# A trunk of macaron FFNs on eight cores: the first activations loaded by whole channel tiles, and the first norm's sums kept open together

**Profiler page.** How to read it: one execution, slowest core, us unless ns; L and a number is a source line. 1 busy time by engine, 2 the same in 40 slices (tenths; PEclk the granted TensorE clock), 3 DMA queues, 4 the chain that set the end, 5 groups by cost and what they waited for, 6 DMA issues and landing times.

```text
span 3291.7 us, 62718 instructions; the slowest of 8 cores (3288.3 to 3291.7 us)
## 1 busy us (share of the span) xinstructions
PE 3267.0 (99%) x21644; PEld 2079.9 (63%) x21644; DVE 1860.7 (57%) x4083; ACT 725.7 (22%) x1356; POOL 443.7 (13%) x523
## 2 busy tenths in 40 slices
PE   8999999999999999999999999999999999999998
PEld 6666666666666666666666666666666666666665
DVE  7767677756677656443454445344757444444445
ACT  3222313223222333111211122111221211131113
POOL 0001300003200022000200011000221200020000
PEclk9999999999999999999999999999999999999999
DMA  8765678764677643454444344444444444355443
GB/s 183 150 104 88 119 149 137 124 115 71 122 135 119 111 75 65 71 86 71 71 73 75 67 71 78 71 71 73 69 73 74 73 73 68 68 103 100 73 74 89
DMA packets 197024, 302.90 MB, mean 92 GB/s; under 512 B 97520, under 2 KB 134000, under 8 KB 196720
## 3 DMA queue, kind: packets, MB, share of 16 engines
q0 software_dynamic: 62640, 227.08, 43.3%
q1 hardware_dynamic: 132448, 69.58, 8.6%
q10 hardware_dynamic: 1632, 2.23, 0.3%
HBM read 497.92 MB, written 30.06 MB: 160 GB/s over the span
## 4 chain that ended last, share of the span: by engine, by line
PE 96%; POOL 1%; DMA 1%; DVE 1%; issue 1%; ACT 0%; SPq 0%; ACTq 0%; DVEq 0%; POOLq 0%
PE ps L798 65%; PE ps L884 27%; PE ps L1029 2%; POOL sb_rstd L701 1%; DMA sb_x<-xT 1%; DVE sb_xn L1403 0%; PE ps L854 0%; DMA sb_wlast<-wpc 0%; PE ps L973 0%; PE ps L986 0%; PE ps L950 0%; PE ps L787 0%; DVE sb_x L1390 0%; POOL sb_ssum L701 0%; PE ps L774 0%
## 5 line engine op out<-in xcount | busy, mean ns | idle before, releaser
L798 PE MATMUL ps<-sb_xn,sb_wbf 128*128 128x408 bf16 (+1 forms) x14208 | 2211.1, 317 | 1.1 <-ACT sb_tmp L1182 0.6
L798 PEld LDWEIGHTS ps<-sb_xn,sb_wbf 128*128 128x128 bf16 x14208 | 1383.4, 98 | 791.7 <-issue 4.8
L1429 DVE TENSOR_TENSOR sb_hid<-ps,sb_tmp 128x408 bf16<-128x408 f32 (+1 forms) x768 | 409.5, 535 | 1134.7 <-PE ps L798 996.5
L884 PE MATMUL ps<-sb_hid,sb_wbf 128*128 128x408 bf16 (+1 forms) x6048 | 940.3, 317 | 2.3 <-DVE sb_x L1439 2.1
L1439 DVE SCALAR_TENSOR_TENSOR sb_x<-ps,sb_x 128x408 f32<-128x408 f32 (+1 forms) x1536 | 765.5, 532 | 137.3 <-PE ps L884 83.7
L1182 ACT ACTIVATE sb_tmp<-ps 128x408 f32<-128x408 f32 (+1 forms) x768 | 359.7, 473 | 2101.4 <-PE ps L798 2087.4
L884 PEld LDWEIGHTS ps<-sb_hid,sb_wbf 128*128 128x128 bf16 x6048 | 590.8, 98 | 341.3 <-issue 5.7
L683 POOL DMA_DIRECT2D sb_wbf<-wpc x430 | 231.5, 540 | 2735.6 <-PE ps L798 1891.3
L701 POOL TENSOR_TENSOR sb_rstd<-sb_rstd,sb_sq 128x1088 f32<-128x1088 f32 x72 | 179.9, 2499 | 50.7 <-ACT sb_sq L1110 44.1
L1403 DVE SCALAR_TENSOR_TENSOR sb_xn<-sb_x,sb_small,sb_rstd 128x408 bf16<-128x408 f32 (+1 forms) x264 | 144.3, 589 | 0.0
L1110 ACT ACTIVATE sb_sq<-sb_x 128x1088 f32<-128x1088 f32 x84 | 92.6, 1107 | 97.7 <-POOL sb_rstd L701 53.0
(11 more groups left out here) (179 smaller groups left out, 904.0 us busy)
## 6 DMA issues: line engine op xcount, KB each, us to landing
sb_wbf<-wpc POOLq DMA_DIRECT2D x430, 512.0 KB, 7.1
sb_cs<-w_cs SPq DMA_DIRECT2D x20, 408.0 KB, 7.0
sb_x<-xT SPq DMA_DIRECT2D x8, 544.0 KB, 16.1
w_xs<-sb_xn SPq DMA_DIRECT2D x16, 272.0 KB, 5.7
sb_U<-w_xs SPq DMA_DIRECT2D x128, 34.0 KB, 4.1
sb_xn<-w_ys SPq DMA_DIRECT2D x128, 34.0 KB, 6.5
yT<-sb_x SPq DMA_DIRECT2D x8, 544.0 KB, 9.1
sb_mc<-w_mc SPq DMA_DIRECT2D x20, 216.0 KB, 5.8
```

Of the source, the lines that this page charges most:

```text
L798: mm = T.matmul(self.bank(g)[:, 0:nsz], w[:, k, :], self.xn[:, h, k, n0:n0 + nsz], start=(k == 0), stop=(k == KT - 1))
L884: mm = T.matmul(self.bank(g)[:, 0:nsz], wv[kk // 2][:, kk % 2, m * 128:(m + 1) * 128], self.hid[:, kk, n0:n0 + nsz], start=(kk == 0), stop ...
L1429: V.tensor_tensor(self.hid[:, j, n0:n0 + nsz], self.bank(self.g[("up", f, c, h, j, n)])[:, 0:nsz], self.tmp[u % 4][:, 0:nsz], ALU.mult).th ...
```

**Old kernel.**

| what | before |
|---|---|
| median time | 3293.1 us |
| the profiled execution's own time | 3292.88 us |
| its span on the slowest core | 3291.7 us |
| TensorE busy | 3267.0 us, 99% of the span |
| VectorE busy | 1860.7 us, 57% |
| ScalarE busy | 725.7 us, 22% |
| GpSimd busy | 443.7 us, 13% |
| TensorE's share of the chain that ended last | 96% |
| median landing of a weight piece (512 KB) | 7.1 us after its issue |

**Reference program.**

```python
def _rmsnorm(x, g):
    xf = x.astype(jnp.float32)
    y = xf * lax.rsqrt(jnp.mean(xf * xf, axis=-1, keepdims=True) + EPS) * g.astype(jnp.float32)
    return y.astype(x.dtype)

def _ffn_half(x, g, w_gu, w_down):
    h = _rmsnorm(x, g)
    gate, up = jnp.split(h @ w_gu, 2, axis=-1)
    return (jax.nn.silu(gate) * up) @ w_down
...
        for i in range(DEPTH):
            x = x + 0.5 * _ffn_half(x, norm_g[i, 0], ffn_w_gate_up[i, 0], ffn_w_down[i, 0])
            h = _rmsnorm(x, norm_g[i, 1])
            j = i // N_MIXERS
            if i % N_MIXERS == 0:
                m, r, im = _s5_mixer(h, s_re[j], s_im[j], ssm_lam_re[j], ssm_lam_im[j], ssm_log_dt[j],
...
            else:
                m, b = _conv_mixer(h, buf[j], conv_w_in[j], conv_w[j], conv_w_out[j])
                new_buf.append(b)
            x = x + m.astype(x.dtype)
            x = x + 0.5 * _ffn_half(x, norm_g[i, 2], ffn_w_gate_up[i, 1], ffn_w_down[i, 1])
        y = _rmsnorm(x, final_norm_g)
```

**Change tried.** The first half of x is loaded as eight DMAs of a whole channel tile, 128 rows of 1088 columns, in place of twelve by chunk of columns and pair of tiles. ScalarE squares one tile at a time over all columns, and TensorE adds it to three sums that are open at once in three PSUM banks; Ln and Exp follow for the three chunks when the last tile is in. GpSimd asks for the first weight piece after two tiles, for the second after five, and for the third after eight. In the first FFN chunk, units run by (piece, chunk of columns) in the order of `FIRSTSEQ`, and VectorE normalises the last chunk of columns behind the second unit. The angles, their sines and their stores move to later slots, and the second half of x is asked for by ScalarE in slots 46 to 49 in place of SyncE. The diff is cut to its core.

```diff
@@ -39,7 +39,10 @@
 NCST = NB + 16
 NPIECEW = 4 * 48 + 24
 ANGB = [(0, 3), (3, 5), (5, 7), (7, 9), (9, 11)]
-ANGS = [2, 5, 8, 11, 14]
+ANGS = [5, 9, 14, 21, 30]
+ANGD = {4: 2, 6: 3, 8: 4, 10: 5, 13: 6, 17: 7, 20: 8, 25: 9, 29: 10}
+FIRST = (0, 0, 0)
+FIRSTSEQ = [(0, 0), (1, 0), (0, 1), (1, 1), (2, 0), (2, 1), (0, 2), (1, 2), (2, 2), (3, 0), (3, 1), (3, 2)]
 NORMS = [(0, 0), (0, 1), (1, 0), (2, 0), (1, 1), (2, 1), (3, 0), (3, 1), (4, 0), (4, 1), (5, 0), (5, 1), (6, 0), (6, 1)]
 FFNS = ([(0, c, 0) for c in range(8)] + [(0, c, 1) for c in range(8)] + [(1, c, 0) for c in range(8)]
         + [(1, c, 1) for c in range(8)] + [(2, c, 0) for c in range(8)] + [(2, c, 1) for c in range(8)]
...
@@ -463,6 +467,11 @@
         return self.bg[name] + 1
 
     @staticmethod
+    def units(f, c, h):
+
+        return FIRSTSEQ if (f, c, h) == FIRST else [(j, n) for j in range(4) for n in range(3)]
+
+    @staticmethod
     def downs(f, c, h):
 
         return LASTDOWN if (f, c, h) == LAST else DOWN
...
@@ -499,28 +508,18 @@
     def sp(self):
         E = self.nc.sync
         xa = self.d_xT[0].rearrange("(k p) n -> p k n", p=128)
-        xb = self.d_xT[1].rearrange("(k p) n -> p k n", p=128)
         E.dma_start(out=self.lam[:].rearrange("p a b -> p (a b)"), in_=self.d_lam).then_inc(self.ld_lam, 16)
         E.dma_start(out=self.small[:], in_=self.d_small).then_inc(self.ld_small, 16)
-        for n, (n0, nsz) in enumerate(PC):
-            for i in (0, 2):
-                E.dma_start(out=self.x[:, 0, 2 * i:2 * i + 2, n0:n0 + nsz],
-                            in_=xa[:, 2 * i:2 * i + 2, n0:n0 + nsz]).then_inc(self.ld_xa[4 * n + i], 16)
-        for i in range(12):
-            E.wait_ge(self.ld_xa[i], 16)
+        for ct in range(0, KT, 2):
+            E.dma_start(out=self.x[:, 0, ct, :], in_=xa[:, ct, :]).then_inc(self.ld_xa[ct], 16)
+        for ct in range(KT):
+            E.wait_ge(self.ld_xa[ct], 16)
         self.sp_cb(0)
         self.sp_b(0)
         E.dma_start(out=self.si["re"][:].rearrange("p a b -> p (a b)"), in_=self.d_s0_re).then_inc(self.ld_s0, 16)
         E.dma_start(out=self.si["im"][:].rearrange("p a b -> p (a b)"), in_=self.d_s0_im).then_inc(self.ld_s0, 16)
-        for i, (b0, b1) in enumerate(ANGB):
-            E.wait_ge(self.a_ang, 3 * i + 3)
-            for b in range(b0, b1):
-                q0, nq = pairs_of(b)
-                E.dma_start(out=self.w_cs[b][:, :, 0:nq * NB],
-                            in_=self.ctab[:, :, q0:q0 + nq, :].rearrange("p a b c -> p a (b c)")).then_inc(self.st_cs, 16)
-        E.wait_ge(self.st_cs, 16 * NBLK)
-        for ct in range(KT):
-            E.dma_start(out=self.x[:, 1, ct, :], in_=xb[:, ct, :]).then_inc(self.ld_xb[ct], 16)
+        for i in range(4):
+            self.sp_angles(i)
         self.sp_prep()
         self.sp_s5(0)
         self.sp_s5(1)
...
@@ -546,9 +545,20 @@
                 E.dma_start(out=yh[:, ct:ct + 2, n0:n0 + nsz], in_=self.x[:, 1, ct:ct + 2, n0:n0 + nsz]).then_inc(self.st_out, 16)
         E.wait_ge(self.st_out, 16 * (6 + KT + 12))
 
+    def sp_angles(self, i):
+
+        E = self.nc.sync
+        E.wait_ge(self.a_ang, 3 * i + 3)
+        for b in range(*ANGB[i]):
+            q0, nq = pairs_of(b)
+            E.dma_start(out=self.w_cs[b][:, :, 0:nq * NB],
+                        in_=self.ctab[:, :, q0:q0 + nq, :].rearrange("p a b c -> p a (b c)")).then_inc(self.st_cs, 16)
+
     def sp_prep(self):
         E = self.nc.sync
         for it in range(5):
+            if it == 1:
+                self.sp_angles(4)
             if it > 0:
                 if it < 4:
                     self.sp_b(it)
...
@@ -668,12 +678,8 @@
         G = self.nc.gpsimd
         n = len(self.piece_src)
         for p in range(n):
-            if p == 0:
-                for i in range(2):
-                    G.wait_ge(self.ld_xa[i], 16)
-            if p == 1:
-                for i in range(2, 12):
-                    G.wait_ge(self.ld_xa[i], 16)
+            for ct in (range(0, 2), range(2, 5), range(5, KT))[p] if p < 3 else ():
+                G.wait_ge(self.ld_xa[ct], 16)
             if NWBF <= p < n - 2:
                 G.wait_ge(self.pe_grp, self.piece_end[p - NWBF])
             if p >= n - 2:
...
@@ -750,18 +755,18 @@
         for i in range(56):
             T.matmul(self.bank(self.g[("norm", 0, 0, 0)])[:, 0:128], self.onesr[:], self.onesr[:], start=True, stop=True)
 
-    def pe_start(self, n):
+    def pe_start(self):
 
         T = self.nc.tensor
-        nsz = PC[n][1]
-        g = self.g[("norm", 0, 0, n)]
-        self.open(g)
-        for i in range(4):
-            T.wait_ge(self.a_sqs, 4 * n + i + 1)
-            for k in range(2):
-                mm = T.matmul(self.bank(g)[:, 0:nsz], self.onesr[:], self.sqs[:, (4 * n + i) % 5, k * nsz:(k + 1) * nsz],
-                              start=(i == 0 and k == 0), stop=(i == 3 and k == 1))
-            mm.then_inc(self.pe_grp if i == 3 else self.pe_sqs, 1)
+        for m in range(KT):
+            T.wait_ge(self.a_sqs, m + 1)
+            for n, (n0, nsz) in enumerate(PC):
+                mm = T.matmul(self.bank(self.g[("norm", 0, 0, n)])[:, 0:nsz], self.onesr[:], self.sqs[:, m % 4, n0:n0 + nsz],
+                              start=(m == 0), stop=(m == KT - 1))
+                if m == KT - 1:
+                    mm.then_inc(self.pe_grp, 1)
+            if m < KT - 1:
+                mm.then_inc(self.pe_sqs, 1)
 
     def pe_last(self, n):
 
...
@@ -859,17 +864,17 @@
         if (f, c, h) == LAST:
             return self.pe_ffn_last()
         T = self.nc.tensor
-        start = (f, c, h) == (0, 0, 0)
+        start = (f, c, h) == FIRST
         if c == 0 and not start:
             self.wait_norm((0, 2, 3, 5)[f], h)
-        for j in range(4):
+        for i, (j, n) in enumerate(self.units(f, c, h)):
             P = self.piece[("gu", f, c, h, j)]
-            self.wait_piece(P)
+            if n == 0:
+                self.wait_piece(P)
             wv = self.wbf[P % NWBF][:, :].rearrange("p (h k c) -> p h k c", h=2, k=KT)
-            for n in range(3):
-                self.pe_acc(self.g[("gate", f, c, h, j, n)], wv[:, 0], h, n, start and j == 0)
-                self.pe_acc(self.g[("up", f, c, h, j, n)], wv[:, 1], h, n)
-                self.pe_slot(*self.slot_of(f, c, h, j * 3 + n))
+            self.pe_acc(self.g[("gate", f, c, h, j, n)], wv[:, 0], h, n, start and j == 0)
+            self.pe_acc(self.g[("up", f, c, h, j, n)], wv[:, 1], h, n)
+            self.pe_slot(*self.slot_of(f, c, h, i))
         P = self.piece[("dn", f, c, h, 0)]
         self.wait_piece(P)
         self.wait_piece(P + 1)
...
@@ -1072,26 +1069,20 @@
             for c in range(8):
                 self.act_ffn(3, c, h)
 
-    def act_start(self, n):
+    def act_start(self):
 
         A = self.nc.scalar
-        n0, nsz = PC[n]
-        for i in range(4):
-            e = 4 * n + i
-            A.wait_ge(self.ld_xa[e], 16)
-            if e >= 5:
-                pn, pi = divmod(e - 5, 4)
-                if pi == 3:
-                    A.wait_ge(self.pe_grp, self.done("norm", 0, 0, pn))
-                else:
-                    A.wait_ge(self.pe_sqs, 3 * pn + pi + 1)
-            A.activation(self.sqs[:, e % 5, 0:2 * nsz].rearrange("p (a b) -> p a b", a=2),
-                         self.x[:, 0, 2 * i:2 * i + 2, n0:n0 + nsz], AF.Square).then_inc(self.a_sqs, 1)
-        A.wait_ge(self.pe_grp, self.done("norm", 0, 0, n))
-        A.activation(self.rstd[:, n0:n0 + nsz], self.bank(self.g[("norm", 0, 0, n)])[:, 0:nsz], AF.Ln,
-                     bias=EPS, scale=1.0 / D).then_inc(self.a_ln, 1)
-        A.wait_ge(self.a_ln, n + 1)
-        A.activation(self.rstd[:, n0:n0 + nsz], self.rstd[:, n0:n0 + nsz], AF.Exp, scale=-0.5).then_inc(self.a_rs, 1)
+        for m in range(KT):
+            A.wait_ge(self.ld_xa[m], 16)
+            if m >= 4:
+                A.wait_ge(self.pe_sqs, m - 3)
+            A.activation(self.sqs[:, m % 4, :], self.x[:, 0, m, :], AF.Square).then_inc(self.a_sqs, 1)
+        for n, (n0, nsz) in enumerate(PC):
+            A.wait_ge(self.pe_grp, self.done("norm", 0, 0, n))
+            A.activation(self.rstd[:, n0:n0 + nsz], self.bank(self.g[("norm", 0, 0, n)])[:, 0:nsz], AF.Ln,
+                         bias=EPS, scale=1.0 / D).then_inc(self.a_ln, 1)
+            A.wait_ge(self.a_ln, n + 1)
+            A.activation(self.rstd[:, n0:n0 + nsz], self.rstd[:, n0:n0 + nsz], AF.Exp, scale=-0.5).then_inc(self.a_rs, 1)
 
     def act_square(self, k, h, m):
 
...
@@ -1204,6 +1194,18 @@
                 A.wait_ge(self.ld_xb[m], 16)
                 self.act_square(0, 1, m)
         self.act_norm(0, 1, s - 82)
+        if s == ANGS[0]:
+            T = self.s5s
+            A.wait_ge(self.d_c, 5)
+            A.activation(T["sn"][:], T["u"][:], AF.Sin).then_inc(self.a_c, 1)
+            A.activation(T["au"][:], T["u"][:], AF.Abs).then_inc(self.a_c, 1)
+            A.wait_ge(self.a_c, 5)
```

(51 more changed lines are left out.)

**Estimate beforehand.** TensorE, busy for 99% of the span, was the bound, so only the start could give time back. The first group, ending at 32.3 us (33.4 with a second square) against 33.36, gave a likeliest one us: 3291.9 us, range 3288.5 to 3295.0.

**Outcome.** The kernel now needs 0.57% more time.

The changed kernel takes 3308.8 us in the median of ten runs, against 3293.0 us for the kernel before: 1.0057 times as long, with a 95% interval of 1.0042 to 1.0073. It is slower by about 16 us, and by 14.4 us between the two profiled executions. (Executions in which one or both dies ran at a lowered clock stay in the medians but are left out of the ratios, here and in the experiments; six of the others lie between 3307.23 and 3309.04 us, and one at 3332.93 pulls the ratio up.)

The account below looks back on a forecast made before the run.

Parts of the forecast that it names:

- The failed step: After the start: moving the angles and the second x off the start costs nothing there; no later stall seen.
- the interleaved units: First FFN chunk, after the first group of matmuls: they let VectorE stay ahead, so no later stall.
- The term that was worked out from the rows: Start of the FFN: the first eight matmuls end near T + 7.8, T being the landing of the last x tile.
- the first group of matmuls: Start of the FFN: its first eight matmuls, paced by eight normalisations of 4.52 us together.
- the worse case: Norm at the start: the last two tiles of x land together, and the first group ends at 33.4 us.
- The early weight pieces: Load of x: a 512 KB piece costs x 2 to 4 us; x held to 27 us could give 3295.6 us.
- the likeliest 24.5: Load of x: landing T of the last tile, in us, expected between 22.5 and 27.
- the second square of 1.1 us: Norm at the start: ScalarE squares two tiles after T if the last two land together, adding 1.1 us.
- the forecast's own sum: From T: square 1.1 us, matmul 0.45, Ln and Exp 0.51, normalisations 4.52; with handovers near T + 7.8.

**Why the prediction was wrong.**

The forecast was 3291.9 us, within 3288.5 to 3295.0; the changed kernel took 3308.8.

**The main cause.** The loss comes mostly from the load of the second half of x. It used to be asked for by SyncE at about 95 us; the change asks for it between 199 and 222 us, where the stores of the S5 tables are under way. With the four tiles asked for last in flight, the issuing of one store takes 12.94 us in place of 4.13, and it lands 17.8 us after its issue began in place of 11.8. ScalarE, which may refill a staging buffer only when that store has landed, waits 12.8 us where it waited 6.8. Its SiLUs stand behind that wait, so TensorE stops for 5.5 us on the slowest core (4.9 to 6.5 on the eight) and works 2.2 us longer at half clock afterwards; 1.0 us was lost just ahead of it. With this one load moved eight slots earlier the changed kernel took 3298.94 us instead of 3308.8. With this one load moved into the late slots, the kernel before rose from 3293.2 to about 3302 us. That is shown from both sides.

**The failed step.** The prediction said that moving the angles and the second half of x off the start costs nothing there, and that no later stall was in sight. The load of x alone brought 5.1 to 5.5 us of stall, 2.2 us at half clock and 1.0 us more. It looked for the price at the place that the work left and not at the place where it was put. The trace of the kernel before had the warning: ScalarE already waited 6.8 us for this store, a wait that cost nothing only because TensorE had that much work in hand. More traffic on top of it was therefore a risk that had to be priced.

**The same step failed for the angles.** In their later slots VectorE's angles held up ScalarE's sines (3.5 us ahead of the first down projection, 4.5 ahead of the second). The SiLU that VectorE needs stood behind the sines, and TensorE waited 4.8 us in the first two down projections; by the third FFN chunk 5.4 us were lost. The prediction counted on the interleaved units to let VectorE stay ahead. They bring three units of 272 columns together, with the angles of two slots among them, but that is so in the first chunk alone, and they are not the cause: with the interleaving kept and the angles spread to other slots, these waits were gone and the kernel took 3304.52 us.

**What was right, and what was luck.** The term that was worked out from the rows had the sign right: the first group of matmuls was forecast to end near 32.3 us, or 33.4 in the worse case, against 33.36 before; the weight load that stood at 33.36 (the tenth, which the prediction counted as the ninth) is at 32.47 now. The early weight pieces did not hold x back: GpSimd was past the last tile at 23.7 us instead of 26.2. That 32.47 lies so near to 32.3 is luck. The last tile landed at 23.1 us, 1.4 us sooner than the likeliest 24.5, and the second square of 1.1 us came after all, because ScalarE takes the tiles in order and one that had landed at 17.5 stood behind; from there the forecast's own sum gives 32.0. The step from this gain to the end of the kernel failed: the four matmuls after the group still took twice their later time, so that only 0.2 us arrive at the first down projection on core 2. In the mean of the eight cores the weight load comes 1.1 us earlier, but TensorE's granted clock rises to full speed 1.4 us later (33.8 us against 32.3), and nothing arrives (60.6 us before and after). With both moves made, the second half of x earlier and the angles spread, the changed kernel took 3295.26 us, 1.0006 times the kernel before (0.9995 to 1.0017): the new start is worth nothing that can be measured here.

**What stays open.** Whether the store is slowed by the bytes of x or by its small packets taking turns with large ones was not tried apart. The Trainium skill, DMA: Bandwidth & Descriptors, section "Queues, rings and completion order", says that each DMA engine serves its queues in turn, a packet at a time; the small loads ahead of the store, whose landing went from 8.5 to 18.6 us, are in line with it but don't prove it. Nor was the late load tried from another engine's queue in the same slots, so what ScalarE's queue adds to it is open too.

**What to carry to other kernels.**

When a change takes work off the start, price it at its new place: look up in the trace of before which waits stand there, also those that cost nothing, because they show how little slack is left. A wait of an engine that only serves the bottleneck becomes a stall as soon as its length passes the work that the bottleneck has in hand. Bulk loads belong into a stretch in which no small store is awaited.

**What was not expected of the hardware.**

With four loads of 544 KB on ScalarE's queue, SyncE's queue became slow in issuing: its longest issue of a 128 KB store went from 4.1 to 12.9 us, more than two thirds of the 17.8 us that this store took to land. And a stall of 5.5 us cost 7.7, because the granted clock of TensorE fell to 0.50 and stayed there until about 249 us, though work had begun again at 244.50.

The start has a spell at half clock too, and on core 2 the clock column hides it. There the weight loads of 408-column matmuls come 0.34 us apart from 32.47 up to 33.83 and 0.18 us apart after it (12 in 2.12 us), while the windows read 1.00: the clock record of this core has its first entry at 34.07 us. On core 1 of the same execution the record begins earlier, and the window of the first normalisations and matmuls reads 0.50:

```profile
28.00:32.00 4.00, 3.67 (x9) 0.92 (x10) 4.00 (x8) 0.49 (x2) 0.00 (x0) 0.50 1.04 175
```

In the changed kernel TensorE waits between the sums of the last tiles, and its first matmuls are paced by the normalisations. Its clock rises to full speed at 33.8 us in the mean of the eight cores (31.4 to 35.1), where it was 32.3 before (30.3 to 34.1). As far as these traces tell, that is where the earlier start of the FFN goes.
